# Attention helper: the turning of step k-1 issued ahead of the value products of step k-2

**Profile.** How to read it: one execution, slowest core, us unless ns; L and a number is a source line. 1 busy time by engine, 2 the same in 40 slices (tenths; PEclk the granted TensorE clock), 3 DMA queues, 4 the chain that set the end, 5 groups by cost and what they waited for, 6 DMA issues and landing times. The chain is left out here.

```text
span 3677.4 us, 53716 instructions
## 1 busy us (share of the span) xinstructions
PE 3320.0 (90%) x23844; PEld 2506.5 (68%) x23844; DVE 1490.0 (41%) x2122; ACT 1063.4 (29%) x1666; POOL 171.5 (5%) x167
## 2 busy tenths in 40 slices
PE   6988788887998886999998799999999998799999
PEld 5856677774443333887886478877887786468877
DVE  3355655556221115333424553334333424553333
ACT  3225433321100002222323642223222323552222
POOL 0002221231000000000000000000000000000000
PEclk8999888997999997999999799999999999699999
DMA  6140000014799995222221032223222221032221
GB/s 243 48 157 1 2 3 3 5 59 168 289 402 421 421 421 216 92 92 92 89 90 58 1 104 92 92 93 114 92 92 92 80 98 58 1 103 92 92 92 40
DMA packets 173986, 441.04 MB, mean 120 GB/s; under 512 B 5954, under 2 KB 97852, under 8 KB 149180
## 3 DMA queue, kind: packets, MB, share of 16 engines
q1 hardware_dynamic: 173756, 437.61, 31.9%
HBM read 435.49 MB, written 2.10 MB: 119 GB/s over the span
## 5 line engine op out<-in xcount | busy, mean ns | idle before, releaser
L338 PE MATMUL banks<-mix_r,ring_r 128*128 128x512 f32 x1680 | 660.2, 393 | 0.0
L338 PE MATMUL banks<-mix_r,ffn_r 128*128 128x512 f32 x1568 | 622.4, 397 | 0.0
L338 PE MATMUL banks<-h_r,ffn_r 128*128 128x512 f32 x1568 | 610.2, 389 | 0.0
L295 DVE TENSOR_TENSOR ring_r<-ring,ffn_r 128x2048 fp32r<-128x2048 f32 (+1 forms) x166 | 354.9, 2138 | 220.5 <-ACT ffn_r L292 220.2
L292 ACT ACTIVATE ffn_r<-ring 128x2048 fp32r<-128x2048 f32 (+1 forms) x166 | 297.4, 1792 | 449.8 <-PE banks L338 440.5
L338 PEld LDWEIGHTS banks<-mix_r,ring_r 128*128 128x128 f32 x1680 | 315.3, 188 | 78.0
L338 PEld LDWEIGHTS banks<-h_r,ffn_r 128*128 128x128 f32 x1568 | 294.3, 188 | 68.5
L338 PEld LDWEIGHTS banks<-mix_r,ffn_r 128*128 128x128 f32 x1568 | 294.3, 188 | 62.2
L2248 PE MATMUL banks<-ring,arena 128*64 128x512 f32 x1120 | 267.9, 621 | 41.3 <-DMA ring<-in_exp_w_gate 18.6
L2874 PE MATMUL banks<-ring_r,ffn_r 128*128 128x512 f32 x704 | 279.3, 397 | 0.0
L2873 PE MATMUL banks<-ffn_r 128*128 128x512 f32 x640 | 251.6, 393 | 4.7 <-DVE arena L2824 4.7
(11 more groups left out here) (451 smaller groups left out, 5240.3 us busy)
## 6 DMA issues: line engine op xcount, KB each, us to landing
ring<-in_exp_w_gate SPq DMA_DIRECT2D x31, 2048.0 KB, 17.3
ring<-in_w_ffn_gate SPq DMA_DIRECT2D x44, 1024.0 KB, 5.2
ring<-in_w_ffn_up SPq DMA_DIRECT2D x44, 1024.0 KB, 7.8
ring<-in_exp_w_down SPq DMA_DIRECT2D x20, 2048.0 KB, 17.6
ring<-in_w_ffn_down SPq DMA_DIRECT2D x20, 2048.0 KB, 7.7
ring<-in_exp_w_up SPq DMA_DIRECT2D x19, 2048.0 KB, 16.3
ring<-in_w_in SPq DMA_DIRECT2D x17, 2048.0 KB, 8.2
arena<-in_exp_w_up SPq DMA_DIRECT2D x13, 2048.0 KB, 18.7
```

Of the source, the lines that this page charges most:

```text
L295: l.did(V.tensor_tensor(lo, x_, hi, ALU.subtract).then_inc(l.sem, 1), name, "lo", v)
L338: ins = TE.matmul(m[1](bank), m[2], m[3], start=m[4], stop=m[5])
```

**Starting point.**

| what | value |
|---|---|
| median of three runs | 3685.2 us |
| span of the profiled execution | 3677.4 us |
| TensorE busy, whole span | 3320.0 us (90%) |
| first block's attention, 275 to 376 us: TensorE busy, granted clock | 85.86 of 101 us, 0.97 |
| same stretch: VectorE, ScalarE busy | 49.45 us, 58.23 us |
| differential heads, second layer, 3160 to 3180 us: TensorE busy, granted clock | 12.40 of 20 us, 0.62 |
| same stretch: VectorE, ScalarE busy | 13.75 us, 11.75 us |

**Computes.**

```python
def gqa_attend(q, k, v):            # first block: 8 heads, 512 queries, 768 keys
    p = softmax(q @ k.T * HEAD_DIM ** -0.5)
    return p @ v
# second block, per layer, 512 queries, causal
# dilated, 6 heads:      softmax(q k^T * s + bias) v
# differential, 4 heads: (softmax(q1 k1^T * s + bias) - lam * softmax(q2 k2^T * s + bias)) v
```

**Modification.** In the loop of TensorE the calls of `turn(k - 1)` and `values(k - 2)` change places. All five attentions use this loop. The operations, their operands and the loops of VectorE and ScalarE are as before.

```diff
                         elif 1 <= k < N:
                             scores(k)
+                        if 1 <= k <= N:
+                            turn(k - 1)
                         if k >= 2:
                             values(k - 2)
-                        if 1 <= k <= N:
-                            turn(k - 1)
```

**Outcome.** Run time went up by 1.2%.

The changed kernel takes 3731.57 us against 3687.23 us (medians of four runs each): a ratio of 1.0122, with a 95% interval of 1.0093 to 1.0151, so 44 us slower. One of the four runs of the changed kernel took 6587.07 us, for a reason that no trace shows; it counts in the median of 3731.57 us (3730.52 us without it) and not in the ratio, and the other three took 3726.75 to 3732.62 us. The profiled execution has a span of 3725.0 us, 47.6 us over the one of before.

The account below looks back on a forecast made before the run. The prediction took a ring through TensorE, VectorE and ScalarE to bound the attentions, not one engine. Losses of 28 + 16 + 6 = 50 us gave 3735 us, range 3708 to 3775 us.

Parts of the forecast that it names:

- The first attention loses 2.0 us a step: First block's attention: value products behind the waiting turning delay ready scores 2.0 us a step, about 1.3 at pair ends; 28 us.
- A lower clock may add 10 to 30 us: First attention: TensorE pausing 2.4 us each step could lower its granted clock, adding 10 to 30 us; stretches the upper range.
- The differential heads lose 16 us: Differential heads: value products between turning and scores lengthen the ring with VectorE, about 1.0 us in 16 steps, about 16 us.
- The dilated heads lose 6 us: Dilated heads: scores run a step further ahead, so a quarter of 24 us was taken, 6 us.
- The way to a faster time: Value products' 69.8 us wait for PSUM copies, hidden by turning first; about 3635 us if mostly on the path; faster: 0.06.

**Why the prediction was right, and where its terms were off.**

The main cause of the slowdown is a wait put in front of work that was ready. In the first block's attention the turning of the weights needs VectorE's scaled weights, which come 2.4 us after the scores end: VectorE, in its own order, scales the weights of a step only behind its wait for the scores of the next (idle for 4.57 us until the scores end at 311.76 us, first head scaled from 311.79, second by 314.11). The value products need nothing new. Before, they filled that time. With the turning first, TensorE idles 2.44 us in each step and does the value products (2.45 us) afterwards, when the next scores could already run. A kernel that keeps the old order and only moves this wait ahead of the value products loses as much: it takes 3718.88 us, 34.1 us more than before, against 30.7 us more with the new order in that attention alone. Whether VectorE could scale earlier was not tried.

In the trace of the changed kernel the first attention is 37.0 us longer, about 25.5 us by the order and the rest by a lower clock that comes with the pauses; the differential heads are 10.5 us longer over both layers.

Point by point:

- *The first attention loses 2.0 us a step, 28 us in all.* Right: 1.9 us a step, 25.5 us in all. This was measured in a kernel with the new order in that attention alone and nine needless products put into each pause, which keep the clock up: there the steps grow from 5.91 to 7.82 us, those at the end of a pair from 6.5 to 7.8 or 7.9 us (1.3 to 1.4 us, where 1.3 us was forecast), and the stage from 110.7 to 136.2 us. With only half of the value products behind the turning, the stage loses 11.5 us.
- *A lower clock may add 10 to 30 us, kept out of the sum.* Right as a mechanism, and it should have stood in the sum. The granted clock of the steady part of the stage falls from 1.00 to 0.89, about every second step takes 9.42 us, and the stage takes 147.7 us in the changed kernel and 144.6 us with the first attention changed alone: 8.4 to 11.5 us over the 136.2 us with the pauses filled. This rests on the traces of the stage: in the whole time the filled kernel is only 1.8 us ahead (3713.71 against 3715.47 us), inside the intervals.
- *The differential heads lose 16 us.* The mechanism was right, the size too large: 5.5 us a layer, 11 us. The term charged the mean length of the value products to each of the 16 steps; the measured cost is 0.7 us a step. The mechanism is read from the timeline (in the step looked at VectorE waits 3.37 us for the scores behind the value products, 0.28 us before); no run moved the wait alone there, and which steps had slack was not tried.
- *The dilated heads lose 6 us.* About 1.8 us a layer on the mean, 3.6 us in all, and traces at a like granted clock differ by less, and not to one side (41.2 us before and 41.8 us after at 0.88; 44.6 us in the old order at 0.78 and 43.6 us in the new at 0.80). A loss by the order is not shown.
- *The way to a faster time: 69.8 us of waiting for ScalarE's copies would be hidden.* It was hidden (1.8 us are left), and the time did not fall, since TensorE stood in front of the turning instead, 230.9 us in the same count against 80.3 us before. The 69.8 us were also less than they seemed: 22.1 us before products and 47.7 us before weight loads, side by side. In a steady step the value products waited 0.33 us for the copies (302.90 us, before) and ended when VectorE's scaling did, so nothing was to be gained by an earlier start. Only behind the last scores of the first attention did the new order gain: 15.0 us to the end of the stage with that attention alone changed, 16.0 us before.

The point forecast, 3735 us, is 3.4 us from the measured 3731.57 us, closer than its terms deserve, and that is luck. Its sum left out a clock loss of 8.4 to 11.5 us and overstated the other terms by about 2.5 us (28 against 25.5), 5 us (16 against 11) and 2 us (6 against 3.6); these errors cancel, and runs of one and the same kernel differ by 10 us and more (3670.92 to 3698.48 us for the kernel before).

Two statements of the Trainium skill bear on this, both on the page "TensorE: Matmul & The Clock Gate". Its section "HAM oscillation — how this bites in real kernels" describes waits between bursts of matmuls after which the clock is low again, in every pass of a loop; in its example they last about 3 to 5 us. This case agrees in kind: the clock falls again and again (0.62 in one group of value products, 1.00 in the group of the step before it). It differs in size: the pauses are shorter, 2.44 us, and about every second step is slow. Its section "Architectural detail: the array is 16× 32×32, not 1× 128×128" says that TensorE's queue can pull weight loads ahead of matmuls in flight. No trace here shows a value product, or its weights, passing the turning that waits: in the changed kernel both start at 307.81 us, behind the turning of 306.39 us.

**What to carry to other kernels.**

On an engine that works in the order of issue, put what is ready ahead of what waits: the value products cost nothing while they covered a wait, and 1.9 us a step once they stood behind it. Before moving a wait forward to hide another one (here VectorE's, to hide the one for ScalarE's copies), find out in the timeline which of the two ends last. And count what a new pause does to TensorE's clock as a term of the sum.

**What the runs showed of the hardware.**

With a pause of 2.44 us in each step the granted clock fell to its lower level in about every second step: it was 1.00 through the pause that ended at 314.21 us and on until 315 us, 0.50 from 316 to 318 us and 1.00 again from 319 us, and 24 value-product instructions took 3.82 in place of 2.46 us. Why every second step is not shown. With a pause of 0.99 us in steps of 6.89 us it stayed at 1.00, and so it did with the pause filled with products whose results were thrown away. With TensorE busy for 86.35 of 90 us (pauses filled) instead of 72.39 of 100 us (not filled), the stage was only 8.4 us shorter (136.2 against 144.6 us): a busy share does not tell how much of the work is useful.
